# Second block of a two-block layer stack on one Trainium2 core: gates used in place in PSUM, one square sum kept in PSUM, convolution tile sums on GpSimd

**Profile.** How to read it: one execution, slowest core, us unless ns; L and a number is a source line. 1 busy time by engine, 2 the same in 40 slices (tenths; PEclk the granted TensorE clock), 3 DMA queues, 4 the chain that set the end, 5 groups by cost and what they waited for, 6 DMA issues and landing times.

```text
span 2228.4 us, 42797 instructions
## 1 busy us (share of the span) xinstructions
PE 2199.2 (99%) x18366; PEld 2159.9 (97%) x18366; DVE 1545.2 (69%) x2588; ACT 1080.6 (48%) x1593; POOL 417.1 (19%) x331
## 2 busy tenths in 40 slices
PE   7999999999999999999999999999999999999998
PEld 7999999999999999999999999999999999999998
DVE  5555666664565567669999988899846447777564
ACT  4345555554544455344333666554545444444443
POOL 5110000000000000088878300570001011100000
PEclk9999999999999999999999999999999999999999
DMA  7766545656556665555555566566555555555652
GB/s 225 191 116 188 152 152 178 187 164 194 176 188 188 189 189 171 162 164 164 184 167 180 175 173 179 162 190 189 177 180 171 157 161 171 167 160 154 208 188 95
DMA packets 378791, 385.86 MB, mean 173 GB/s; under 512 B 14086, under 2 KB 371862, under 8 KB 378408
## 3 DMA queue, kind: packets, MB, share of 16 engines
q1 hardware_dynamic: 374394, 378.54, 55.8%
q0 software_dynamic: 2464, 3.21, 1.5%
q10 hardware_dynamic: 1744, 1.38, 0.2%
HBM read 380.72 MB, written 4.12 MB: 173 GB/s over the span
## 4 chain that ended last, share of the span: by engine, by line
PE 91%; DVE 4%; DMA 2%; ACT 1%; issue 1%; SPq 1%; POOL 0%; ACTq 0%; DVEq 0%
PE ps L461 28%; PE ps L471 28%; PE ps L466 28%; DMA raw<-in_w_in_dram 2%; DVE wlo L412 1%; PE ps L2611 1%; PE ps L2660 1%; ACT whi L405 1%; PE ps L2456 1%; PE ps L2640 0%; PE ps L2427 0%; PE ps L2439 0%; PE ps L2680 0%; DVE op_lo L547 0%; DVE arena L1963 0%
## 5 line engine op out<-in xcount | busy, mean ns | idle before, releaser
L405 ACT ACTIVATE whi<-raw 128x1024 fp32r<-128x1024 f32 (+1 forms) x688 | 723.7, 1057 | 878.4 <-PE ps L471 840.7
L412 DVE TENSOR_TENSOR wlo<-raw,whi 128x1024 fp32r<-128x1024 f32 x554 | 672.8, 1223 | 472.9 <-ACT whi L405 472.0
L461 PE MATMUL ps<-op_hi,whi 128*128 128x256 f32 (+1 forms) x5440 | 786.6, 287 | 5.0 <-DVE op_lo L1395 4.2
L466 PE MATMUL ps<-op_lo,whi 128*128 128x256 f32 (+1 forms) x5440 | 773.0, 284 | 1.1 <-DVE op_lo L1714 0.6
L471 PE MATMUL ps<-op_hi,wlo 128*128 128x256 f32 (+1 forms) x5440 | 771.8, 284 | 0.3 <-POOL wlo L412 0.3
L461 PEld LDWEIGHTS ps<-op_hi,whi 128*128 128x128 f32 x5440 | 705.9, 188 | 14.6 <-issue 6.6
L466 PEld LDWEIGHTS ps<-op_lo,whi 128*128 128x128 f32 x5440 | 706.8, 188 | 1.9 <-DVE op_lo L547 1.0
L471 PEld LDWEIGHTS ps<-op_hi,wlo 128*128 128x128 f32 x5440 | 706.3, 188 | 0.6 <-POOL wlo L412 0.5
L412 POOL TENSOR_TENSOR wlo<-raw,whi 128x1024 fp32r<-128x1024 f32 x134 | 332.4, 2491 | 1051.3 <-ACT whi L405 1050.9
L1847 DVE SCALAR_TENSOR_TENSOR ps<-arena,param_cols,ps 128x257 f32<-128x257 f32 (+6 forms) x448 | 183.3, 490 | 0.4
L1529 DVE SCALAR_TENSOR_TENSOR arena<-arena,nslopes,ps 128x128 f32<-128x128 f32 (+1 forms) x64 | 23.5, 410 | 48.2 <-PE ps L2427 46.4
(11 more groups left out here) (386 smaller groups left out, 1404.2 us busy)
## 6 DMA issues: line engine op xcount, KB each, us to landing
raw<-in_e_w_in_dram SPq DMA_DIRECT2D x96, 1024.0 KB, 5.4
raw<-in_w_in_dram SPq DMA_DIRECT2D x84, 1024.0 KB, 5.3
raw<-in_o_w_in_dram SPq DMA_DIRECT2D x64, 1024.0 KB, 5.8
raw<-in_e_w_out_dram SPq DMA_DIRECT2D x32, 1024.0 KB, 5.3
raw<-in_w_out_dram SPq DMA_DIRECT2D x16, 1024.0 KB, 5.3
raw<-in_w_ple_gate_dram SPq DMA_DIRECT2D x16, 1024.0 KB, 5.3
raw<-in_o_w_out_dram SPq DMA_DIRECT2D x16, 1024.0 KB, 5.3
arena<-cum_rows SPq DMA_DIRECT2D x16, 544.0 KB, 6.4
```

The source lines that it names most:

```text
L405: nc.scalar.activation(half_view(whi[c % 2], c, n), half_view(raw[c % RING], c, n), ACT.Copy).then_inc(hi_ready, 1)
L412: own.tensor_tensor(half_view(wlo[c % 2], c, n), half_view(raw[c % RING], c, n), half_view(whi[c % 2], c, n).bitcast(F), ALU.subtract).the ...
L461: nc.tensor.matmul(o, hi8[c % 2][:, k, n * P:(n + 1) * P], MH[:, t, off:off + NT], start=(i % cpp == 0 and k == 0 and not (joint and n)), ...
L466: nc.tensor.matmul(o, hi8[c % 2][:, k, n * P:(n + 1) * P], ML[:, t, off:off + NT], start=False, stop=False, skip_group_check=joint)
```

**Starting point.**

- median of the timed runs: 2229.52 us
- the profiled execution: time, span: 2230.15 us, 2228.4 us
- TensorE matmul: 2199.2 us busy, 99% of the span
- VectorE / ScalarE / GpSimd: 69% / 48% / 19%
- granted TensorE clock, mean: 0.996

**Task.**

```python
def ssd_mixer(xs, Bm, Cm, dt_f, dt_b, z, ...):
    xbc = silu(depthwise_conv(concatenate([xs, Bm, Cm], -1), conv_w, conv_b))    # 5 taps
    ...                                                                           # dt = softplus(dt_raw + bias), scans
    return rmsnorm(y * silu(z), norm_g)

def conformer_conv(val, gate, dw_w, dw_b, ln_g, ln_b):
    u = val * sigmoid(gate)
    u = depthwise_conv(u, dw_w, dw_b)                                             # 31 taps
    return silu(layernorm(u, ln_g, ln_b))

def even_layer(h, ...):
    u = rmsnorm(h, norm_g)
    z_a, xs, Bm, Cm, dt_f, dt_b, z_b, glu_v, glu_g = split_cols(u @ w_in, IN_E_SIZES)
    y_a = ssd_mixer(xs, Bm, Cm, dt_f, dt_b, z_a, ...)
    y_b = conformer_conv(glu_v, glu_g, ...) * silu(z_b)
    return h + concatenate([y_a, y_b], -1) @ w_out
```

**Modification.** It does four things, all in the even layer. (1) TMP is gone. In `gg` VectorE scales the pair where it lies in PSUM, ScalarE takes the sigmoid there, and VectorE's product reads it there; in `z2` ScalarE takes the silu in place and VectorE's product reads it there. The product now releases the banks (`acc_free`), which in `gg` the scaling and in `z2` the silu did. (2) The running sum of squares of the mixer's output stays in PSUM banks 4 and 5 until its last step. (3) GpSimd adds the convolution tiles 0 to 14 into CSUM, at fixed places between its low parts; VectorE adds tile 15. VectorE's clearing of CSUM is gone. (4) Three one-off semaphores of GpSimd become one counter, `pool_built`.

```diff
-TMPC = {"gg": 0, "z2": 8}
+GATES = {"gg": 0, "z2": 8}
...
+        SQ_PSUM = ps[:, 4:6, 0:T2]
...
-            nc.scalar.activation(SQZ[:, 0 if j == 0 else 1 + j % 2, :, 0:src.shape[-1]], src, ACT.Square).then_inc(sq_done, 1)
+            o = SQZ[:, 0 if j == 0 else 1 + j % 2, :, 0:src.shape[-1]]
+            nc.scalar.activation(SQ_PSUM if (e, j) == (0, 0) else o, src, ACT.Square).then_inc(sq_done, 1)
...
-            nc.vector.tensor_tensor(SQZ[:, 0, :, 0:NT], SQZ[:, 0, :, 0:NT], SQZ[:, 1 + j % 2, :, 0:NT], ALU.add).then_inc(sq_used, 1)
+            total = SQZ[:, 0, :, 0:NT]
+            nc.vector.tensor_tensor(SQ_PSUM if e == 0 and j < 7 else total, SQ_PSUM if e == 0 else total, SQZ[:, 1 + j % 2, :, 0:NT],
+                                    ALU.add).then_inc(sq_used, 1)
...
+            def conv_add(tile):
+                pool.wait_ge(S("conv_done"), tile + 1)
+                if tile:
+                    pool.wait_ge(S("conv_added"), tile)
+                    ins = nc.gpsimd.tensor_tensor(CSUM[:, 0:T2], CSUM[:, 0:T2], GU[:, tile, :], ALU.add)
+                else:
+                    ins = nc.gpsimd.tensor_copy(CSUM[:, 0:T2], GU[:, 0, :])
+                ins.then_inc(S("conv_added"), 1)
+
+            for i in range(ST["gg"].chunks):
+                halves(pool, "pool", ST["gg"].c0 + i + 2)
+                if i in (6, 9, 12):
+                    conv_add(i // 3 - 2)
+            for i in range(ST["xs"].chunks):
+                halves(pool, "pool", ST["xs"].c0 + i + 2)
+                if i % 4 == 1:
+                    conv_add(3 + i // 4)
             for i in range(ST["bc"].chunks):
                 halves(pool, "pool", ST["bc"].c0 + i + 2)
+                if i % 4 == 1:
+                    conv_add(7 + i // 4)
...
             side("zb2")
+            conv_add(11)
             for i in range(ST["z2"].chunks):
                 halves(pool, "pool", ST["z2"].c0 + i + 2)
+                if i % 4 == 1 and i > 1:
+                    conv_add(11 + i // 4)
...
-            def via_tmp(fn, name, NT):
-
-                def evac(j, par):
-                    if TMPC[name] + j >= 2:
-                        act.wait_ge(S("tmp_used"), TMPC[name] + j - 1)
-                    nc.scalar.activation(TMP[:, par, :, 0:NT], ps[:, pairof(par), 0:NT], fn).then_inc(acc_free, 1)
-                return evac
+            def in_psum(fn, name, j):
+                x = ps[:, pairof((ST[name].p0 + j) % 2), 0:T2]
+                nc.scalar.activation(x, x, fn).then_inc(S("gate_in_psum"), 1)
...
             def gg_sigmoid(j):
-                act.wait_ge(acc_free, ST["gg"].p0 + j + 1)
-                t_ = TMP[:, (ST["gg"].p0 + j) % 2]
-                nc.scalar.activation(t_, t_, ACT.Sigmoid).then_inc(S("gg_sig"), 1)
+                act.wait_ge(S("gg_scaled"), j + 1)
+                in_psum(ACT.Sigmoid, "gg", j)
...
-                    dve.wait_ge(acc_free, s.p0 + j + 1)
-                    d = dst[:, tl(j), 0:NT]
-                    V.tensor_tensor(d, d, TMP[:, par, :, 0:NT], ALU.mult).then_inc(S("tmp_used"), 1)
-                return evac
+            def times(dst, name, j):
+                dve.wait_ge(S("gate_in_psum"), GATES[name] + j + 1)
+                d = dst[:, tl(j), :]
+                V.tensor_tensor(d, d, ps[:, pairof((ST[name].p0 + j) % 2), 0:T2], ALU.mult).then_inc(acc_free, 1)
...
-                    v.do(V.tensor_tensor(CSUM[:, 0:T2], CSUM[:, 0:T2], x, ALU.add))
+                    if tile < DT - 1:
+                        dve.sem_inc(S("conv_done"), 1)
+                    else:
+                        dve.wait_ge(S("conv_added"), DT - 1)
+                        v.do(V.tensor_tensor(CSUM[:, 0:T2], CSUM[:, 0:T2], x, ALU.add))
...
             def gg_scale(j, par):
-                by_r12(TMP[:, par], j, par)
+                x = ps[:, pairof(par), 0:T2]
+                V.tensor_tensor(x, x, rstd[:, :].unsqueeze(1).to_broadcast([P, 2, T2]), ALU.mult).then_inc(S("gg_scaled"), 1)
 
             def gg_times(j):
-                dve.wait_ge(S("gg_sig"), j + 1)
-                d = GU[:, tl(j), :]
-                V.tensor_tensor(d, d, TMP[:, (ST["gg"].p0 + j) % 2], ALU.mult).then_inc(S("tmp_used"), 1)
+                times(GU, "gg", j)
...
-            v.do(V.memset(CSUM[:, 0:T2], 0.0))
             side("gg", gg_scale, extra=conv_gg, pre=h2s_early)
```

More of the change, by code:

```diff
@@ L123 @@
 META_CUT = 512 - T2
-TMPC = {"gg": 0, "z2": 8}
+GATES = {"gg": 0, "z2": 8}
 ONE_BANK = ("zuz",)
 TURN_AFTER = (2, 3, 5, 6)
+BUILT = {n: i + 1 for i, n in enumerate(["masks_ready", "tri_built", "ends_zeroed", "vm_zeroed"])}
 class Steps:
@@ L744, in _ @@
             g.sync()
-            pool.sem_inc(S("masks_ready"), 1)
+            pool.sem_inc(S("pool_built"), 1)
             pool.wait_ge(S("hid_summed"), 2)
@@ L778, in _ @@
             g.sync()
-            pool.sem_inc(S("tri_built"), 1)
+            pool.sem_inc(S("pool_built"), 1)
             one("dt")
-            for n in ("gg", "xs"):
-                side(n)
+            def conv_add(tile):
[14 more added lines that the diff above has]
+                    conv_add(3 + i // 4)
             for i in range(ST["bc"].chunks):
                 halves(pool, "pool", ST["bc"].c0 + i + 2)
+                if i % 4 == 1:
+                    conv_add(7 + i // 4)
                 if i == 4:
@@ L816, in _ @@
             g.sync()
-            pool.sem_inc(S("vm_zeroed"), 1)
+            pool.sem_inc(S("pool_built"), 1)
             m = MW[0:GRID, :]
@@ L1184, in _ @@
                     if pr == 0:
-                        act.wait_ge(S("ends_zeroed"), 1)
+                        act.wait_ge(S("pool_built"), BUILT["ends_zeroed"])
                     act.wait_ge(S("x_psum"), G + 1)
@@ L1201, in ya_square @@
             def ya_square(j):
-                act.wait_ge(S("tmp_used"), TMPC["z2"] + j + 1)
+                act.wait_ge(acc_free, ST["z2"].p0 + j + 1)
                 square_pair(act, 0, j, XS[:, 2 * j:2 * j + 2, :])
@@ L1222, in z2_evac @@
                     act.wait_ge(S("y_used"), 2 * SG + SEED)
-                via_tmp(ACT.Silu, "z2", T2)(j, par)
+                in_psum(ACT.Silu, "z2", j)
             side("z2", z2_evac, pre=z2_pre, extra=zb2_silu)
@@ L1286, in vo_copies @@
                     else:
-                        act.wait_ge(S("vm_zeroed"), 1)
+                        act.wait_ge(S("pool_built"), BUILT["vm_zeroed"])
                         o, at = (slice(0, META), slice(0, HD)) if w == 4 else (slice(96, P), slice(HD, P))
@@ L1775, in _ @@
             side("gv", gv_evac, extra=gv_extra)
-            def times(dst, name, NT, per=2, base=0):
-                s = ST[name]
-                def evac(j, par):
-                    dve.wait_ge(acc_free, s.p0 + j + 1)
-                    d = dst[:, tl(j), 0:NT]
-                    V.tensor_tensor(d, d, TMP[:, par, :, 0:NT], ALU.mult).then_inc(S("tmp_used"), 1)
-                return evac
+            def times(dst, name, j):
+                dve.wait_ge(S("gate_in_psum"), GATES[name] + j + 1)
+                d = dst[:, tl(j), :]
+                V.tensor_tensor(d, d, ps[:, pairof((ST[name].p0 + j) % 2), 0:T2], ALU.mult).then_inc(acc_free, 1)
             one("dt")
@@ L1876, in conv_gg @@
                     if k % 4 == 0:
-                        dve.wait_ge(S("tmp_used"), TMPC["gg"] + k // 8 + 1)
+                        dve.wait_ge(acc_free, ST["gg"].p0 + k // 8 + 1)
                     conv31(k // 4, k % 4)
@@ L1893, in _ @@
             conv31(3, 3)
-            dve.wait_ge(S("tmp_used"), TMPC["gg"] + 8)
+            dve.wait_ge(acc_free, ST["xs"].p0)
             for d in range(2):
@@ L1937, in _ @@
             dve.wait_ge(S("d_landed"), 32)
-            dve.wait_ge(S("ends_zeroed"), 1)
+            dve.wait_ge(S("pool_built"), BUILT["ends_zeroed"])
             def seg(n):
@@ L2018, in z2_times @@
             def z2_times(j, par):
-                times(XS, "z2", T2)(j, par)
+                if j == 0:
+                    dve.wait_ge(acc_free, ST["z2"].p0)
+                times(XS, "z2", j)
                 if j % 2 == 1:
-                    dve.wait_ge(S("tmp_used"), TMPC["z2"] + j + 1)
+                    dve.wait_ge(acc_free, ST["z2"].p0 + j + 1)
                     dve.sem_inc(src_ready, 1)
@@ L2551, in _ @@
             pe.wait_ge(S("a_nat_ready"), 1)
-            pe.wait_ge(S("tri_built"), 1)
+            pe.wait_ge(S("pool_built"), BUILT["tri_built"])
             for d in range(2):
```

5 lines of the change are left out of this document (2 added, 3 removed).

**Predicted.** TensorE bounds the kernel, so only its waits count. A stall of 5.0 us, 1.6 us of clock and three terms of 0 make +6.6 us on 2228.4, a median of 2236.1 us, range 2233.7 to 2238.4.

**Outcome.** Change in run time: +0.28%.

The changed kernel takes **2236.05 us** (median of 9, 2234.63 to 2238.01) against 2229.52 (9 runs, 2227.75 to 2231.49): a ratio of 1.0028, 95% interval 1.0019 to 1.0037. It is slower, by 0.28%: the interval lies clear of 1, though its lower end is just under the 0.2% that the prediction calls measurable. The forecast was 2236.1. The profiled execution took 2236.72 us with a span of 2235.0.

A forecast was written before the change was run, and what follows sets the result against it.

The forecast's parts named there:

- What bounds the kernel: Whole kernel: TensorE busy 2199.2 of 2228.4 us; 39 us off VectorE counts only at three TensorE waits.
- The stall: Pair 2 of gg waits for VectorE's product behind the softplus chain: 5.0 us late, bounds 4.9 and 5.1.
- The clock: Behind pair 2's wait in gg TensorE's clock falls to the lower level: 1.6 us lost, bounds 0 and 3.2.
- The sum: All terms together: 5.0 + 1.6 + 0 + 0 + 0 = +6.6 us, median 2236.1 us, +0.30%.
- The later pairs of gg and GpSimd's additions: No pair of gg after pair 2 waits again, 0; GpSimd's additions of about 0.76 us hide, 0.
- The end of bc: First seg operation is held by GpSimd's addition of tile 11: 0, bounds -0.45 (not held) and +0.3.
- the prediction's sign: After bc, sign of being right: the first seg operation starts right at the end of a GpSimd addition.
- The end of z2: VectorE's chain before the channel sum keeps its length: 0, bounds -0.1 and +0.3.
- (a): Pair 2 of gg: no stall, product ends before 980.83, only bc's end gains; 2229.1 us; chance 0.05.
- (b): Stall in gg, but the clock stays and seg isn't held; 2234.1 us; chance 0.11.
- (c): Stall comes back at later pairs of gg, or clock stays low twice as long; 2238 to 2239; chance 0.06.
- (d): Most a lighter VectorE could bring: all three waits gone, no stall; 2226.4 us; chance 0.01.

The follow-up runs named there:

- run 2: Changed kernel with the gate of gg alone back in SBUF, the scaling releasing the banks; 2228.99 us, 0.9997 of before.
- run 5: Changed kernel with all sixteen additions into CSUM back on VectorE, none on GpSimd; one execution, stretch from softplus's reciprocal to span end 1261.9 us.
- run 1: Changed kernel with VectorE's first product of gg moved inside the softplus chain, behind the first step of its series; 2230.87 us, 1.0005 of before.
- run 6: Changed kernel itself, unedited, profiled a second time; one execution, stretch from softplus's reciprocal to span end 1262.1 us.
- run 3: Changed kernel with 36 unused matmuls added just ahead of pair 2 of gg, keeping TensorE at work during the wait; 2233.8 us, 1.0021 of before.
- run 7: Changed kernel with GpSimd's addition of tile 11 moved from the end of bc into the second chunk of z2; one execution, 2234.18 us.
- run 8: Changed kernel with the first product of gg early in the softplus chain and convolution steps spread over bc and z2; 2227.30 us, 0.9993 of before.

**Why the prediction was right, step by step.**

**What bounds the kernel.** TensorE's waits decided. The 41 us off VectorE (39 forecast) moved nothing: run 2 gives the heavier products of `gg` back and run 5 the additions, and neither stretch changes by more than 0.2 us (run 2 beside run 1, run 5 beside run 6). The lighter products of `z2` were given back in no run; but run 1 has all that the change takes off VectorE and no stall, and its stretch is 0.1 under the kernel before.

**The stall.** Forecast 5.0 us, measured 4.92 in both profiles of the changed kernel, and 5.0 of stretch in run 3. The step held in its parts: the chain takes as long as in the earlier trace rows (its last operation 2.40 us, 2.46 before, most of what the stall is shorter by), the product takes 0.72 us, and 0.05 us pass until the matmul. The product's 16 instances are all within 0.70 to 0.72 us, where the product of two SBUF operands took 0.73; the 0.065 us for a PSUM source, which the Trainium skill ("VectorE: DVE Perf Modes", the section on the trn2 errata) gives, are not seen.

```profile
L1801 DVE TENSOR_TENSOR arena<-arena,ps x16: 701/722/722, 983.8 to 1506.8; 128x544 f32<-128x544 f32 x16
```

**The clock.** Forecast 1.6 us from the earlier trace rows, with 3.2 as the upper bound. Measured by the 24 matmuls 2.5 in the first profile and 1.5 in the second (2.9 and 1.6 by the stretches of run 3). The term was in its range; its single value was too exact, since the half clock lasted 6.8 us in the one profile and 3.4 in the other behind the same wait.

**The sum.** 5.0 + 1.6 = 6.6 was forecast; the stretches differ by 1262.1 - 1255.6 = 6.5 and 1263.4 - 1255.6 = 7.8 us in the two profiles, the medians by 6.5. The profiled execution stayed near the forecast 2236.75 although its clock cost 0.9 us more than forecast, because its `gg` began 1.2 us earlier than in the profile of before (971.6 against 972.8). That is an offset that no step of the prediction had, so the hit to 0.03 us is luck. So is the median's hit to 0.05 us: nine executions lie between 2234.63 and 2238.01, and the clock alone moves one of them by about 1 us.

**The later pairs of gg and GpSimd's additions.** Forecast 0 and 0. No other pair waits. The cover is thin, though: without the stall, in run 1, pair 3 waits 0.17 us for the product of pair 1. The additions take 781 ns on average (0.76 estimated), and TensorE nowhere waits longer for a low part of GpSimd:

```profile
L791 POOL TENSOR_TENSOR conv_sum<-conv_sum,arena 128x272 f32<-128x272 f32 x14 | 10.9, 781 | 4.4 <-DVEq L1873 4.4
```

**The end of bc.** Forecast 0, by a held operation: VectorE saves the addition of the earlier trace rows and loses it to GpSimd's. From the end of the tile to the end of `seg`'s first operation 1265.38 - 1264.44 = 0.94 us pass, 1.01 before (1257.60 to 1258.61, with the 0.44 us of the addition in it); the wait for the copy stays at 0.8. Run 7 shows the hold by taking GpSimd's addition away. In the trace the held operation starts 0.33 us into GpSimd's addition and ends with it; the prediction's sign was that it starts at the end. The Trainium skill ("SBUF — State Buffer", section on who interferes with whom) has this as an exclusive lock of the shared ports: an operation of VectorE with two SBUF operands contends with one of GpSimd that reads SBUF, and the one issued first blocks the other. The rows agree, 0.48 against 0.18 us.

**The end of z2.** Forecast 0. The wait for the channel sum is 0.9 us in the list of waits, 0.8 before, and run 2, where this part of the change stays, ends level with the kernel before.

**The rivals.** (a) needed a shorter chain, and the chain is as long as before. No stall at all is what run 1 makes of the change, 1255.5 of stretch, with one product put thirteen operations of VectorE earlier. (b) needed a clock that stays, and an operation that isn't held; neither was so. (c) came true in one of its parts, in one execution: in the first profile the clock stayed low twice as long, which cost 0.9 us more than forecast (1.3 by the stretch) and not 2; no later pair waited, and the median shows none of it. (d) put the most that a lighter VectorE could bring at 3.1 us; run 8, which was built for it, got 1.6 of stretch.

**What to carry to other kernels.**

Where a change moves the release of a buffer from one instruction to a later one on the same engine, list what that engine has between the two; here it was a whole `softplus` chain, and 41 us off a covered engine could not pay for 5 us there. Two cures work equally well here by the stretch: the early release back (run 2), or the releasing instruction ahead of the long chain (run 1). Neither makes the change faster than the kernel before, since VectorE was covered. And a wait of TensorE can cost more than its length: price the clock behind it as a range.
